# Moving the start of each prompt quarter by 64 frames in a streaming encoder kernel on eight cores

## The edit

The main part of a core begins 128 frames later than before (`start = q * 2048 + 128`), and the 64 frames before it (`LEAD`) are now output from tile 0, so that the part of the prompt that a core outputs begins 64 frames later, in the middle of a gating block. The halo kept after layers 0 to 3 is 160, 128, 96 and 64 columns; tile 0 has 416, 384, 352 and 320 columns in the MLPs. The main part is 1984 columns instead of 2048, and tile 4 has 448 columns: 384 that follow tile 3, and a segment of 64 (`SEG5`) with its own histories, taken from a table or, where a core's mask is 1, from the columns before it. Streams are spread over cores as 3, 4, 4 and 5 instead of 4 each; the segment holds the fifth stream of the last quarter's core. The first quarter's core has the first 64 frames in its fourth stream slot.

```diff
-TS, TM, XE = 256, 2048, 128
+TS, TM, XE = 256, 1984, 128
+LEAD, TAIL, SEG5 = 64, 384, 64
-MIX0 = (0, 0, 32, 128)
-OUT0 = (0, 32, 128, HALO)
-Z0 = {0: 0, 2: 112}
-C0 = {1: 0, 3: 128}
-D0 = {1: 28, 3: 156}
+MIX0 = (0, 0, 32, 64)
+OUT0 = (0, 32, 64, HALO - LEAD)
+Z0 = {0: 0, 2: 48}
+C0 = {1: 0, 3: 64}
+D0 = {1: 28, 3: 92}
 def span(j, a):
-    return (a, T0 - a) if j == 0 else (T0 + 512 * (j - 1), 512)
+    return (a, T0 - a) if j == 0 else (T0 + 512 * (j - 1), 512 if j < NT - 1 else TAIL + SEG5)
...
     def gate_cols(l, j, gi):
+        if j == NT - 1 and gi == 3:
+            return TAIL, 0, SEG5, 1
     def conv_cols(l, j):
-        if j > 0:
-            return 512
-        return 504 if l == 1 else 346
+        if j == NT - 1:
+            return TAIL + 30 + SEG5
+        return 512 if j > 0 else 376 + HALO - OUT0[l]
...
         # V groups: the last group of tile 4 has 64 stationary columns, 512 moving ones as before
-                    ins = pe.matmul(PS(b), lhsT=hs(k, g0, 128), rhs=RAfull(s, k), start=(k == 0), stop=(k == KC - 1))
+                    ins = pe.matmul(PS(b, 512, 0, nr), lhsT=hs(k, g0, nr), rhs=RAfull(s, k), start=(k == 0), stop=(k == KC - 1))
...
         def zsave(l, j, g):                       # DVE, even layers, tile 4
+            if j == NT - 1:
+                dve.scalar_tensor_tensor(out=ZEXT(q, 15 + TAIL, 15), in0=ZEXT(q, TAIL, 15), scalar=pt(C_MASK), in1=st5, op0=ALU.mult,
+                                         op1=ALU.add).then_inc(*DMX.inc((l, "zhist5", g)))
+                dve.tensor_copy(out=hz[:, g * 15:g * 15 + 15], in_=ZEXT(q, TAIL, 15)).then_inc(*DMX.inc((l, "zsave", j, g)))
+                dve.tensor_copy(out=st5, in_=ZEXT(q, TAIL + 30 + SEG5 - 15, 15)).then_inc(*DMX.inc((l, "znew5", g)))
...
         def pooled(l, j, g):                      # DVE, even layers, tile 0; the starts move here from tile 1
+                starts = [(3 * 79 + 15, hh + 192)] + ([(331 + 32, 32)] if l == 0 else [])
+                for e, (src, dst) in enumerate(starts):
+                    dve.tensor_tensor(out=edge[:, 16 * e:16 * e + 16], in0=WSUM(l, j, src, 16), in1=pt(C_ICNT + g * 16, 16), op=ALU.mult)...
+                for e, (src, dst) in enumerate(starts):
+                    dve.tensor_tensor(out=PB(l, j, g, 16, dst), in0=edge[:, 16 * e:16 * e + 16], in1=ZEXT(q, src, 16), op=ALU.subtract)...
-            if j == 1:
-                dve.tensor_tensor(out=tmp, in0=WSUM(l, j, 15, 16), in1=pt(C_ICNT + g * 16, 16), op=ALU.mult)...
-                dve.tensor_tensor(out=PB(l, j, g, 16), in0=tmp, in1=ZEXT(q, 15, 16), op=ALU.subtract)...
...
         def cin(l, j, g):                         # DVE, odd layers
-                if j == 1:
-                    dve.tensor_scalar(out=E16(g, 0, 30), in0=E16(g, e, 30), scalar1=pt(C_MASK), scalar2=None, op0=ALU.mult)...
-                else:
-                    dve.tensor_copy(out=E16(g, 0, 30), in_=E16(g, 512, 30))...
+                e = 376 + HALO - OUT0[l] if j == 1 else 512
+                dve.tensor_copy(out=E16(g, 0, 30), in_=E16(g, e, 30))...
...
                 if j == NT - 1:                   # was one product of 512 columns and one of 30
+                    dve.tensor_tensor(out=E16(g, 30, TAIL), in0=PS(v, TAIL), in1=sg[:, 0:TAIL], op=ALU.mult)...
+                    dve.tensor_tensor(out=E16(g, 60 + TAIL, SEG5), in0=PS(v, SEG5, c0=TAIL), in1=sg[:, TAIL:n], op=ALU.mult)...
+                    dve.scalar_tensor_tensor(out=E16(g, 30 + TAIL, 30), in0=E16(g, TAIL, 30), scalar=pt(C_MASK), in1=st5, ...)
+                    dve.tensor_tensor(out=hz[:, g * 30:g * 30 + 30], in0=PS(v, 30, c0=TAIL - 30), in1=sg[:, TAIL - 30:TAIL], ...)
+                    dve.tensor_tensor(out=st5, in0=PS(v, 30, c0=e), in1=sg[:, e:e + 30], op=ALU.mult)...
```

More of the change, by code:

```diff
@@ L167, in build_program @@
     dh = sb("dh", [P, 8], F32)
+    s5 = sb("s5", [P, 120], F32)
+    s5d = sb("s5d", [P, 8], F32)
+    edge = sb("edge", [P, 32], F32)
     epsb = sb("epsb", [P, 1], F32)
@@ L376, in build_program @@
     OV = cnt("v_rows_stored", 16)
+    S5 = cnt("fifth_state_landed", 16)
+    S5O = cnt("fifth_state_stored", 16)
+    S5D = cnt("fifth_d_state_landed", 16)
+    LNT5 = cnt("lntab5_landed", 16)
     YO = cnt("y_stored", 16)
@@ L395, in norm_span @@
             return T0 + 3 * 512, XE
-        return span(j, {"mix": MIX0[l], "ffn": OUT0[l], "fin": HALO}[which])
+        return span(j, {"mix": MIX0[l], "ffn": OUT0[l], "fin": OUT0[l]}[which])
     def vgroups(l, j):
@@ L621, in even @@
                     pp = (h % 2) * 64
-                    ins = pe.matmul(PS(bank[(l, "ck", j, h // 2)], wd, pp, pp + 64, o), lhsT=VN(gi)[:, h * 64:(h + 1) * 64],
-                                    rhs=WMT(l, v, h, wd, i0), start=True, stop=True)
+                    ins = pe.matmul(PS(bank[(l, "ck", j, h // 2)], wd, pp, pp + 64, o), lhsT=VN(gi)[0:nr, h * 64:(h + 1) * 64],
+                                    rhs=WMT(l, v, h, wd, i0)[0:nr], start=True, stop=True)
                 ins.then_inc(*GRP.inc((l, "chunk", j, gi)))
@@ L1071, in dconv_cols @@
     def dconv_cols(l, j):
-        if j > 0:
-            return 512
-        return 392 if l == 1 else 262
+        if j == NT - 1:
+            return TAIL + 2 + SEG5
+        return 512 if j > 0 else 264 + HALO - OUT0[l]
     def zext_cols(l, j):
-        return 527 if j > 0 else 491 if l == 0 else 363
+        if j == NT - 1:
+            return TAIL + 30 + SEG5
+        return 527 if j > 0 else 331 + HALO - OUT0[l]
     def dve_prog(dve, w):
@@ L1092, in norm_k @@
                 w.wait_ge(GRP, (l, "U", j, 3) if l % 2 == 0 else (l, "Db", j, 3))
+                if l % 2 == 0 and j == 3:
+                    w.wait_ge(OV, (l, 2))
             elif which == "mix" and l > 0:
@@ L1098, in norm_k @@
                 w.wait_ge(OV, (l, 1))
-                if l > 0:
-                    w.wait_ge(GRP, (l, "poolw", 0, 3))
+            if (l, which, j) == (2, "mix", 3):
+                w.wait_ge(GRP, (l, "poolw", 0, 3))
             if (l, which, j) == (0, "mix", 4):
@@ L1161, in wsum @@
                 w.wait_ge(DMX, (l, "zpad", g))
+            if j == NT - 1:
+                w.wait_ge(DMX, (l, "zhist5", g))
             if j > 0 or g > 0:
@@ L1240, in v_rows, with v_rows5 @@
                 dve.tensor_tensor(out=v, in0=v, in1=LNV(l, 1), op=ALU.add).then_inc(*DMX.inc((l, "vrow", vi)))
+        def v_rows5(l):
+            w.wait_ge(LNT5, l)
+            w.wait_ge(DMX, (l, "vf5"))
+            dve.tensor_tensor(out=VROW5(), in0=VROW5(), in1=LNV5(0), op=ALU.mult).then_inc(*DMX.inc((l, "vg5")))
+            w.wait_ge(DMX, (l, "vg5"))
+            dve.tensor_tensor(out=VROW5(), in0=VROW5(), in1=LNV5(1), op=ALU.add).then_inc(*DMX.inc((l, "vrow", 2)))
         def even(l, j):
@@ L1747, in even @@
             w.wait_ge(DMX, (l, "znew", 3))
-            sp.dma_start(out=o_pool[:, i * 300:i * 300 + 240], in_=mixf[:, 5 * 256:5 * 256 + 240]).then_inc(*ZO.inc((l, 0)))
+            sp.dma_start(out=o_pool[:, i * 360:i * 360 + 240], in_=mixf[:, 5 * 256:5 * 256 + 240]).then_inc(*ZO.inc((l, 0)))
             for gi in range(2):
                 w.wait_ge(DMX, (l, "vrow", gi))
-                sp.dma_start(out=segs(dstv[:, gi, i, :], 2), in_=VROW(l, gi)).then_inc(*OV.inc((l, gi)))
+                sp.dma_start(out=segs(dstv[:, gi, i, :], 4), in_=VROW(l, gi)).then_inc(*OV.inc((l, gi)))
+            if l > 0:
+                w.wait_ge(S5O, (l - 1, "s5"))
+            sp.dma_start(out=s5[:, 0:60], in_=stp_d[:, i * 300 + 240:(i + 1) * 300]).then_inc(*S5.inc((l, "s5")))
+            w.wait_ge(GRP, (l, "U", 3, 3))
+            for v in range(2):
+                sp.dma_start(out=LNV5(v), in_=segs(lntab_d[0:64, (2 * i + v) * 512:(2 * i + v + 1) * 512], 4)).then_inc(*LNT5.inc(l))
             w.wait_ge(DMX, (l, "zsave", NT - 1, 3))
             sp.dma_start(out=out_rows(o_pool, i, 4, 5)[:, 0], in_=hz[:, 0:60].rearrange("p (g r) -> p g r", g=4)).then_inc(*ZO.inc((l, 1)))
+            w.wait_ge(DMX, (l, "znew5", 3))
+            sp.dma_start(out=out_rows(o_pool, i, 5, 6)[:, 0], in_=s5[:, 0:60].rearrange("p (g r) -> p g r", g=4)).then_inc(*S5O.inc((l, "s5")))
+            w.wait_ge(DMX, (l, "vrow", 2))
+            sp.dma_start(out=segs(o_v5[:, i * 512:(i + 1) * 512], 4), in_=VROW5()).then_inc(*OV.inc((l, 2)))
         def odd(l):
@@ L1837, with _streams @@
 _NC_CACHE = {}
+TPC = 2048
+def _streams(c):
+    first, count = ((0, 3), (3, 4), (7, 4), (11, 5))[c % 4]
+    return [(slot, 16 * (c // 4) + first + slot) for slot in range(count)]
 def _prep_inputs(inp):
@@ L1888, in _prep_inputs, with st @@
     poolw = np.transpose(np.asarray(inp["b_pool_w"], f), (2, 0, 1, 3)).reshape(P, 2 * 4 * 128)
-    def st(v, H):
-        v = np.asarray(v, f).reshape(2, 8, 4, H, 4, P)
-        v = np.transpose(v, (1, 5, 0, 2, 4, 3))
-        return v.reshape(8, P, -1)
-    stp = st(inp["state_pool"], 15)
-    stc = st(inp["state_conv_c"], 30)
-    std = st(inp["state_conv_d"], 2)
```

(49 more changed lines are left out.)

193 lines of the change are left out of this document (136 added, 57 removed).

## What the kernel has to compute

```python
def chunk_gating(u, v, w_s, b_s):          # blocks of 128 frames, from position 0
    ...
    mixed = jnp.einsum("hij,nbjhc->nbihc", w_s * mask[None], vp)
    return u * (mixed + bias)

def even_mixer(h, pos0, hist_pool, w_in, w_out, ...):
    z = h @ w_in                            # 1024 -> 1536: U, V, Z
    a = gelu(z[..., :1024]); u = a[..., :512]
    v = layer_norm(a[..., 512:], a_ln_g, a_ln_b)
    ya = chunk_gating(u, v, a_w_s, a_b_s)
    xb_ext = concat([hist_pool, z[..., 1024:]])          # history of 15 rows
    pooled = multiscale_pool(xb_ext, pos0)   # trailing sums / min(w, pos + 1), less the row itself
    yb = einsum(pooled, b_pool_w) * b_scale
    return concat([ya, yb]) @ w_out, v, xb_ext[:, -15:]

def odd_mixer(h, hist_c, hist_d, w_in, w_out, ...):
    z = h @ w_in                            # 1024 -> 2560: Cv, Cg, Db, Dc, Dx
    c_ext = concat([hist_c, Cv * sigmoid(Cg)])           # history of 30 rows
    c = silu(layer_norm(causal_dwconv(c_ext, c_conv_w) + c_conv_b))
    d_ext = concat([hist_d, Dc * Dx])                    # history of 2 rows
    d = Db * causal_dwconv(d_ext, d_conv_w)
    return concat([c, d]) @ w_out, c_ext[:, -30:], d_ext[:, -2:]

for layer in range(4):
    x = x + mixer(rms_norm(x, norm_mix_g[layer]))
    x = x + square(relu(rms_norm(x, norm_ffn_g[layer]) @ w_ff1[layer])) @ w_ff2[layer]
y = rms_norm(x, final_norm_g)
```

## Baseline

| | value |
|---|---|
| median time, three executions | 3180.08 us |
| lowest and highest | 3178.01 and 3665.09 us |
| span of the profiled execution, slowest core | 3178.5 us |
| spans of the eight cores | 3163.0 to 3178.5 us |
| TensorE (PE) busy | 3013.6 us, 95% |
| VectorE (DVE) busy | 1780.7 us, 56% |
| ScalarE (ACT) busy | 935.0 us, 29% |
| GpSimd (POOL) busy | 585.9 us, 18% |

### Its profile

The page is one execution under the profiler, slowest core; times in us unless marked ns, Lnnn a source line. Parts: engine busy times, 40 slices in busy tenths (PEclk is TensorE's granted clock), DMA queues, the critical chain, the costliest instruction groups (busy, mean ns, idle before and its releaser), DMA issues.

```text
span 3178.5 us, 46051 instructions; the slowest of 8 cores (3163.0 to 3178.5 us)
## 1 busy us (share of the span) xinstructions
PE 3013.6 (95%) x15862; PEld 1433.2 (45%) x15862; DVE 1780.7 (56%) x2778; ACT 935.0 (29%) x1604; POOL 585.9 (18%) x490
## 2 busy tenths in 40 slices
PE   6889999999788999999999999999988899999998
PEld 3334444444334444444444445454443444455444
DVE  5777533347436774333588774333664567543347
ACT  3443111123442331111243431111335323211123
POOL 2243000013321230000240330000332113100012
PEclk9999999999999999999999999999999999999999
DMA  9023214031352113031130313032025303113003
GB/s 220 13 33 49 36 18 55 1 54 29 79 103 42 27 29 54 1 55 27 27 59 11 50 32 54 1 55 44 10 53 108 70 14 54 27 27 54 14 14 120
DMA packets 112718, 144.71 MB, mean 46 GB/s; under 512 B 10384, under 2 KB 84496, under 8 KB 112240
## 3 DMA queue, kind: packets, MB, share of 16 engines
q0 software_dynamic: 79520, 107.47, 20.7%
q1 hardware_dynamic: 32976, 34.30, 4.0%
HBM read 204.96 MB, written 11.45 MB: 68 GB/s over the span
## 4 chain that ended last, share of the span: by engine, by line
PE 75%; DVE 11%; issue 5%; POOL 3%; ACT 2%; DMA 2%; SPq 0%; DVEq 0%; ACTq 0%; POOLq 0%
PE ps L759 30%; PE ps L739 28%; PE ps L550 8%; DVE h_sb L1104 3%; PE ps L639 3%; DVE ws L1479 3%; POOL acc L1579 2%; PE ps L660 2%; PE ps L579 1%; PE ps L676 1%; PE ps L650 1%; DMA ring<-w_in_odd 1%; DMA ws<-ws 1%; DVE x_sb L1116 1%; POOL accb L1579 1%
## 5 line engine op out<-in xcount | busy, mean ns | idle before, releaser
L759 PE MATMUL ps<-ws,ring 128*128 128x512 bf16 (+4 forms) x5120 | 1055.8, 366 | 12.1 <-DVE ws L1479 5.5
L739 PE MATMUL ps<-h_sb,ring 128*128 128x512 bf16 (+4 forms) x5120 | 1046.6, 365 | 9.2 <-DVE ws L1289 3.6
L1116 DVE TENSOR_TENSOR x_sb<-ps,x_sb 128x512 f32<-128x512 f32 (+4 forms) x880 | 516.9, 645 | 623.7 <-PE ps L759 608.8
L1043 ACT ACTIVATE ws<-ps 128x512 f32<-128x512 f32 (+4 forms) x640 | 363.0, 567 | 1377.9 <-PE ps L739 1335.7
L759 PEld LDWEIGHTS ps<-ws,ring 128*128 128x128 bf16 x5120 | 499.6, 98 | 555.6 <-issue 35.6
L739 PEld LDWEIGHTS ps<-h_sb,ring 128*128 128x128 bf16 x5120 | 502.1, 98 | 541.5 <-issue 12.9
L1479 DVE TENSOR_TENSOR ws<-ws 128x512 bf16<-128x512 f32 (+4 forms) x640 | 499.4, 781 | 418.3 <-ACT ws L1043 417.6
L550 PE MATMUL ps<-h_sb,ring 128*128 128x512 bf16 (+6 forms) x2240 | 473.3, 367 | 16.8 <-DMA ring<-w_in_odd 8.3
L550 PEld LDWEIGHTS ps<-h_sb,ring 128*128 128x128 bf16 x2240 | 216.7, 98 | 260.7 <-issue 39.8
L1104 DVE SCALAR_TENSOR_TENSOR h_sb<-x_sb,ptab_sb,nrs 128x512 bf16<-128x512 f32 (+5 forms) x328 | 319.7, 998 | 25.9 <-ACT nrs L839 25.8
L1579 POOL TENSOR_TENSOR acc<-acc,sqb 128x512 f32<-128x512 f32 (+4 forms) x220 | 298.4, 1356 | 143.4 <-ACT sqb L805 122.3
(11 more groups left out here) (137 smaller groups left out, 1198.1 us busy)
## 6 DMA issues: line engine op xcount, KB each, us to landing
ring<-w_ff POOLq DMA_DIRECT2D x64, 1024.0 KB, 10.3
ws<-ws SPq DMA_DIRECT2D x128, 135.0 KB, 2.8
ring<-w_in_odd POOLq DMA_DIRECT2D x10, 1024.0 KB, 12.1
yT<-x_sb SPq DMA_DIRECT2D x8, 1024.0 KB, 4.1
ring<-w_in_even POOLq DMA_DIRECT2D x6, 1024.0 KB, 15.7
x_sb<-xin POOLq DMA_DIRECT2D x3, 2048.0 KB, 49.6
ring<-w_out_even POOLq DMA_DIRECT2D x4, 1024.0 KB, 30.0
ring<-w_out_odd POOLq DMA_DIRECT2D x4, 1024.0 KB, 14.3
```

Of the source, the lines that this page charges most:

```text
L739: ins = pe.matmul(PS(b, n), lhsT=RA(s, k, c % 4), rhs=hs(k, c0, n), start=(k == 0), stop=(k == KC - 1))
L759: ins = pe.matmul(PS(bs[o - o0], n), lhsT=RB(s, k % 4, o), rhs=ACTB(k, n), start=(k == 0), stop=(k == KC - 1))
L1043: act.activation(out=RT(q, n), in_=PS(bank[(l, "1", p, j, c)], n), func=AF.Relu).then_inc(*AEV.inc((l, "relu", p, j, c)))
L1116: dve.tensor_tensor(out=xs(o, c0, n), in0=PS(bank[(l, *name, "mm", j, o)], n), in1=xs(o, c0, n), op=ALU.add).then_inc(*XUP.inc((l, *name, ...
```

## A guess before measuring

The prediction took TensorE to set the time almost everywhere: 37 us saved by columns, less 7 us of terms against, of which 1 returns, gives 31 us saved. It expected 3149 us, between 3136 and 3166, with 0.93 for within 2%.

## On the chip

Faster: a run takes 0.82% less time than it did.

| | before | changed |
|---|---|---|
| ratio of the times, 95% interval | 1 | 0.9918 [0.9901, 0.9935] |
| time | 3179.05 us (median of six) | 3153.0 us (3179.05 times the ratio) |
| time of the profiled execution | - | 3155.97 us |
| span of the slowest core | 3178.5 us | 3154.2 us |
| spans of the eight cores | 3163.0 to 3178.5 us | 3139.4 to 3154.2 us |

The changed kernel is 26 us faster, 0.8%. A program on eight cores has a second, slower state, which three of its six executions fell into, so that their plain median (3233.18 us) is above this; the ratio leaves such executions out.

The account below looks back on a forecast made before the run.

Parts of the forecast that it names:

- 37 us by columns: Last tile of layers 0 and 1: 1376 matmuls lose 64 columns at 27 ns each, 37 us saved.
- Nothing gained or lost in layers 2 and 3: Layers 2 and 3: the first tile widens by the 64 columns the last tile loses, so they lose no columns.
- 3 us for the edge operations in layer 0's first tile, of which tile 1 returns 1: Layer 0: 16 edge operations of about 175 ns added in the first tile, 3 us; tile 1 loses eight, 1 us.
- 2 us for layer 2 and the split operations of the last tile: Layer 2 and the last tile's split operations: 2 us against the saving, as most run under a busy TensorE.
- The forecast's opposite case: Last tile's mixers: new histories add about ten exposed operations per group; four layers at 11 us cancel the saving, 3187 us.
- 2 us of the saving lost in the long convolution's idle time: Convolution part of the odd layers: some 2 us of the saving go to idle time.
- 1 us for the final normalisation: Final normalisation of tile 0: eight operations of 480 ns widen by a quarter, costing about 1 us.
- 1 us returned by a fuller TensorE in tile 0: Layer 3's tile 0: when narrow it did not fill TensorE, so 1 us of the cost returns.

## Looking back

### Why the prediction was right, and the term that was off most

The forecast was 31 us saved, 3149 us, within 3136 to 3166; measured were 26 us, 3153.0 us. **The main cause of the gain:** the last tile, tile 4, has 64 columns fewer in all layers; layers 2 and 3 give them back in tile 0, and layers 0 and 1 do not. That is 1376 matmuls of 64 columns fewer, 36.5 us, mostly where TensorE is nearly always busy. **The main cause of the shortfall:** the separate history of the last 64 columns splits VectorE's work in tile 4, and at the end of the odd layers' short convolution VectorE is the slower engine. With the short convolution of this tile alone put back into one run of 448 columns, the two short convolutions and the first MLP units behind them took 347.6 us instead of 354.7 (median of the cores), and the kernel 3147.3 us.

- *37 us by columns* (1376 matmuls at 27 ns). Right. One pass of the MLP over tile 4, 128 matmuls, fell from 27.63 to 24.24 us, 26.5 ns each, and 1376 times that is 36.5 us. With all histories of the last 64 columns taken out, the kernel took 3144.5 us against 3180.6, 36 us less. The Trainium skill, "TensorE: Matmul & The Clock Gate", section "Step-by-step: what each phase is for", has one column of the moving operand enter per cycle; an estimate from that, 64 columns at 2.4 GHz, is 26.7 ns, and the trace agrees with 26.5.
- *Nothing gained or lost in layers 2 and 3.* Right where TensorE is full: layer 2's MLP changed by 0.4 us in 464.8. With the old widths of tile 0 put back in these two layers the kernel took 3121.6 us, 31 us less than the changed one, so the wider tile 0 costs somewhat less than the 36.5 us of its columns.
- *3 us for the edge operations in layer 0's first tile, of which tile 1 returns 1.* The forecast had a net loss of 2 us, and there was none. The first tile's step did grow, by about 1 us, but tile 1's shrank by 2.5 to 3.0, and the whole mixer of layer 0 went from 224.4 to 220.6 and 220.3 us where its columns say 1.7 less. A likely reason is that the two operations that left tile 1 each waited for the one before it; that was not tried alone.
- *2 us for layer 2 and the split operations of the last tile, "mostly under a busy TensorE".* This is the step that failed, by size and by place. Taking all splits out returned 9.7 us (3144.5 against 3154.2, both timed together). With the short convolution alone unsplit, 7.1 us came back in the short convolutions of layers 1 and 3 and the MLP units behind them, and taking out the other splits as well brought these stages no further down (347.4 us). With the long convolution alone unsplit the kernel took 3148.6 and 3144.3 us, but the long convolutions themselves took no less than before that edit; where those 4 to 9 us come from stays open, and the returns of the two edits do not add up. The work of the last tile of layer 1's short convolution comes in four groups of channels. They took VectorE, which never waits there for TensorE, 27.0 us before and 28.3 us after, while TensorE's matmuls of these groups fell from 28.1 to 25.5 us (32 per group, by the mean times of their forms); unsplit, VectorE took 26.2. So the slower engine's time stayed at 28 us, and the stage at 143.2 and 143.4 us. The low busy share of VectorE, 56% over the span, hid a stretch in which it is the limit. The forecast's opposite case, new chains fully exposed in all four layers at 11 us each, did not come: all splits together cost 9.7 us.
- *Why small operations cost so much.* One product of 512 columns took 0.68 us; its successors of 384 and 64 columns take 0.55 and 0.21, together more, for 64 columns fewer, and each 2-column operation 0.16 to 0.22 us. The Trainium skill, "VectorE: DVE Perf Modes", section "The TRN2 errata — SBUF-src ops pay a fixed extra latency per instruction", gives an fp32 `tensor_tensor` addition of N columns (N + 151) / 0.96 ns, and 691 ns for 512; estimates by that formula are 557 ns for 384 columns and 224 for 64. The products here took 0.68, 0.55 and 0.21 us, which is near it.
- *2 us of the saving lost in the long convolution's idle time.* Somewhat more was lost. From the MLP unit ahead to the end of layer 1's long convolution the columns say 6.2 us less and two profiles show 5.4 and 3.7; in layer 3 they say 1.4 less and the stretch grew by 0.6 and 0.8.
- *1 us for the final normalisation, 1 us returned by a fuller TensorE in tile 0.* The time behind the last weight load did not grow (median 10.3 us before, 10.3 and 10.2 after), and the last two MLP units, which by columns stay equal, shrank by 2.2 us in both profiles. Both errors were small and to the good.

By totals the sum closes: 36.5 less 9.7 for the splits is 27, measured 26. Stage by stage it closes less well. With all splits out, the two short convolutions and the units behind them still take 3 us more than their columns say, and layer 3's long convolution with the unit ahead 2 more; layer 0's mixer and the last two units take 1 and 2 less. That the total fell so near the middle of the range is in part luck, as errors of both signs met: the split term was nearly 8 us too small and the long convolutions' 1 to 3, while the edge, tail and last-unit terms were some 6 us too dear.

### What to carry to other kernels

Price columns on TensorE from the rows by form and trust them where the stage has no idle time; then, for each stage in which a second engine works without gaps, compare its time per step with TensorE's *after* the change, since the faster TensorE becomes, the more of the other engine's small operations lie bare. A new boundary inside a tile is paid in instructions, not in columns: two pieces of 384 and 64 columns are dearer than one of 512. To read effects below 0.5%, lay two traces over each other by an instruction that both issue equally often, take each stage's time on each core, and only then the median of the cores. The other order, the difference of the cores' median positions, shows 187.8 us in one profile of the changed kernel for the last unit of layer 2 with layer 3's long convolution, where the median of the cores' own times is 184.5. A second profile tells which stages repeat.

### What the hardware showed beyond the question

**A late engine can cost the clock too.** In layer 1's first MLP unit the granted clock was 1.00 on six of the eight cores before and 0.95 on the other two; in both profiles of the changed kernel it was 0.83 to 0.89 on all eight. Stretches of 5 us around the unit's start, changed kernel, second profile, core 4 (start and end, length, busy us and count of PE, PEld, DVE, ACT and POOL, granted clock, DMA share and GB/s):

```profile
1075.00:1080.00 5.00, 2.63 (x12) 0.91 (x10) 4.28 (x12) 0.36 (x2) 0.52 (x1) 1.00 0.91 137
1080.00:1085.00 5.00, 1.77 (x6) 0.94 (x7) 3.26 (x6) 1.73 (x3) 0.00 (x0) 0.73 1.16 211
1085.00:1090.00 5.00, 5.00 (x19) 2.40 (x18) 2.03 (x4) 2.02 (x4) 0.18 (x1) 0.58 0.42 73
1090.00:1095.00 5.00, 5.00 (x33) 3.03 (x31) 4.36 (x5) 3.41 (x7) 3.87 (x3) 1.00 0.00 0
```

TensorE was busy for 2.63 and 1.77 us of 5 ahead of the fall, waiting 4.82 us for VectorE's last product; then 64 matmuls of 384 columns took 13.46 us, against 10.56 at full clock in the kernel before, whose wait at this place was 1.93 us. The mean of 0.58 is mostly the lower of the two levels, 1.2 GHz. With the short convolution in one run the mean clock of this unit was 0.90 to 1.00. So part of what the splits cost in layer 1 is not their own time but that of matmuls run at the lower level behind the wait. In layer 3's first unit the clock was 0.89 on five of the eight cores already before the change, and the change took it to no more than 0.92 on any.

**VectorE slows while GpSimd adds.** In the kernel before, two multiply-adds of 384 columns on VectorE took 2.15 us beside a GpSimd addition and 1.14 us without one:

```profile
1069.18 2.15 DVE L1104 SCALAR_TENSOR_TENSOR h_sb<-x_sb,ptab_sb,nrs 128x384 bf16<-128x384 f32 x2
```

```profile
1069.25 1.67 POOL L1579 TENSOR_TENSOR acc<-sqb 128x512 f32<-128x512 f32 x1 [14.61 <-ACT sqb L805]
1073.82 2.95 POOL L1579 TENSOR_TENSOR acc<-acc,sqb 128x512 f32<-128x512 f32 x2 [2.90 <-ACT sqb L805]
1081.22 2.94 POOL L1579 TENSOR_TENSOR acc<-acc,sqb 128x512 f32<-128x512 f32 x2 [4.46 <-ACT sqb L805]
```

The last line of additions, a pair, lies over this pair of 512-column taps of the short convolution, which took 2.44 us; taps without GpSimd beside them took 1.61:

```profile
1080.60 2.44 DVE L1414 SCALAR_TENSOR_TENSOR ws<-ws,ptab_sb 128x512 f32<-128x512 f32 x2 [0.92 <-ACT ws L983]
1101.02 1.61 DVE L1414 SCALAR_TENSOR_TENSOR ws<-ws,ptab_sb 128x512 f32<-128x512 f32 x2 [0.92 <-ACT ws L983]
```

Two of the four groups in the last tile lie beside additions, so 1.7 of VectorE's 27.0 us there are due to them. The change did not remove this: its taps of 450 columns took 2.37 us beside an addition and 1.48 without. The Trainium skill, "GPSIMD Engine Reference", section "Specifications", says that GpSimd shares its SBUF interfaces with VectorE and contends with VectorE instructions that have two SBUF inputs. The trace agrees: the products that read PSUM and SBUF stayed at 0.68 to 0.69 us, beside additions too.
